# Boundary of output layers: second token tile handed on by single feature tiles, first slot's products between them

### Which function is being tuned?

```python
h = h + rms_norm(mix(rms_norm(h, pre_gain)) @ w_out, post_gain)
n2 = rms_norm(h, next_pre_gain)
u = n2 @ w_next          # first projection of the next sublayer
def rms_norm(x, g):
    return x * rsqrt(mean(x * x, -1) + EPS) * g
```

### What does the change do?

For the second token tile, VectorE multiplies by the gain in two halves and adds the residual in pieces of 128, 128, 256, 256 and 256 features, with the second half of the gain product and the first four low parts between the pieces. The residual's count so ends at 9 instead of 8. TensorE turns the second tile one feature tile at a time: the first four ahead of the slot, the others between the slot's products, one behind each of the first four feature tiles. Each feature tile's four products with the high part are issued when its high part is there, and its two products with the low part behind them. Feature tiles `kt` and `kt + 4` share a PSUM bank (in the diff layer neighbours do, as before). ScalarE counts each high part by itself. The three warming products between the first and second tile's turns are gone. Only the waits' counts change elsewhere.

```diff
+        def turned_slot(s0, pair, hi, lo, pre):
+            for kt in range(KT):
+                nc.tensor.wait_ge(S("xhi_" + pre), kt + 1)
+                for t in range(2):
+                    for n, w in enumerate((whi, wlo)):
+                        nc.tensor.matmul(PS[pair][:, t, 0:SEQ], w[:, s0 % 4, kt, t * P:t * P + P], hi[:, kt],
+                                         start=kt == 0 and n == 0, stop=False)
+                nc.tensor.wait_ge(S("xlo_" + pre), kt + 1)
+                for t in range(2):
+                    ins = nc.tensor.matmul(PS[pair][:, t, 0:SEQ], whi[:, s0 % 4, kt, t * P:t * P + P], lo[:, kt],
+                                           start=False, stop=kt == KT - 1)
+                turn_second(pre, kt + 4)
+            return ins
...
+        TAG_OF = {"mlp": "postmix", "ret": "postmlp", "ffn0": "postret", "diff": "postffn0", "ffn1": "postdiff"}
+        H_SECOND = (5, 6, 7, 7, 8, 8, 9, 9)
...
                 pair_in(u0, it, body // 2)
-                feature_slot(s0, u0 % 2, hi, lo, ready=ready if j == 0 else None, pace=pace).then_inc(slot_done, 1)
                 if pre and j == 0:
+                    turned_slot(s0, u0 % 2, hi, lo, pre).then_inc(slot_done, 1)
                     pe_spread(pre)
+                else:
+                    feature_slot(s0, u0 % 2, hi, lo, ready=ready if j == 0 else None).then_inc(slot_done, 1)
...
+        def turn_place(pre, kt):
+            if pre == "diff":
+                return kt // 2, kt % 2 * SEQ
+            return kt % 4, kt // 4 * SEQ
+        def turn(pre, kt, c):
+            bank, at = turn_place(pre, kt)
+            return nc.tensor.transpose(AUX[bank][:, at + c * P:at + c * P + P], ht[:, c, kt * P:kt * P + P], ident)
+        def turn_second(pre, kt):
+            if kt >= KT:
+                return
+            if pre != "diff" and kt >= 4:
+                nc.tensor.wait_ge(S("xlo_" + pre), kt - 3)
+            nc.tensor.wait_ge(S("h_" + TAG_OF[pre]), H_SECOND[kt])
+            ins = turn(pre, kt, 1)
+            if kt < 4 if pre != "diff" else kt % 2 == 0:
+                ins.then_inc(S("turn_" + pre), 1)
+            else:
+                is_full(ins, f"turn_{pre}{turn_place(pre, kt)[0]}")
         def pe_turn(pe, tag, pre):
-            banks = [fill(f"turn_{pre}{b}") for b in range(4)]
-            for c in range(2):
-                for b in range(4):
-                    pe.wait_ge(S("h_" + tag), 4 * c + b + 1)
-                    for q in range(2):
-                        kt = 2 * b + q
-                        ins = nc.tensor.transpose(banks[b][:, q * SEQ + c * P:q * SEQ + c * P + P],
-                                                  ht[:, c, kt * P:kt * P + P], ident)
-                    if c:
-                        is_full(ins, f"turn_{pre}{b}")
-                if c == 0:
-                    keep_warm(LAYER_OF[pre], 3)
+            for b in range(4):
+                fill(f"turn_{pre}{b}")
+            for kt in range(KT):
+                if kt % 2 == 0:
+                    pe.wait_ge(S("h_" + tag), kt // 2 + 1)
+                turn(pre, kt, 0)
+            for kt in range(4):
+                turn_second(pre, kt)
+        def after_turn(eng, pre, kt):
+            bank = turn_place(pre, kt)[0]
+            if pre != "diff" and kt < 4:
+                eng.wait_ge(S("turn_" + pre), kt + 1)
+            else:
+                full(eng, f"turn_{pre}{bank}")
+        def turned_tile(pre, kt):
+            bank, at = turn_place(pre, kt)
+            return AUX[bank][:, at:at + SEQ]
...
-                sp.wait_ge(S("h_postffn1"), 6 + 2 * n)
+                sp.wait_ge(S("h_postffn1"), 7 + 2 * n)
...
-                k = full(act, f"turn_{pre}{b}")
-                for q in range(2):
-                    kt = 2 * b + q
-                    ins = nc.scalar.activation(xhi[:, kt, 0:SEQ], k[:, q * SEQ:q * SEQ + SEQ], ACT.Copy,
-                                               scale=pcol(PRE_GAIN[pre], kt))
-                ins.then_inc(S("xhi_" + pre), 1)
+            for kt in range(KT):
+                after_turn(act, pre, kt)
+                nc.scalar.activation(xhi[:, kt, 0:SEQ], turned_tile(pre, kt), ACT.Copy, scale=pcol(PRE_GAIN[pre], kt))\
+                    .then_inc(S("xhi_" + pre), 1)
...
+            def gained(u, c, lo, hi, base):
+                return nc.vector.tensor_tensor(yt[:, c, base + lo:base + hi], PS[u % 2][:, c, lo:hi],
+                                               gp[:, base + lo:base + hi], ALU.mult)
+            def residual(c, lo, hi):
+                nc.vector.scalar_tensor_tensor(ht[:, c, lo:hi], yt[:, c, lo:hi], rc[:, c:c + 1], ht[:, c, lo:hi],
+                                               ALU.mult, ALU.add).then_inc(S("h_" + tag), 1)
+            def low(kt):
+                dve.wait_ge(S("xhi_" + pre), kt // 2 * 2 + 2 if pre == "diff" else kt + 1)
+                nc.vector.scalar_tensor_tensor(xlo[:, kt, 0:SEQ], turned_tile(pre, kt), pcol(PRE_GAIN[pre], kt),
+                                               xhi[:, kt, 0:SEQ].bitcast(F32), ALU.mult, ALU.subtract)\
+                    .then_inc(S("xlo_" + pre), 1)
             for j in range(count):
                 s = FIRST[name] + j
                 half, g = part_of(name, j)
                 u = pair_first[name] + half
                 if g == group - 1:
-                    a = slice(half * 512, half * 512 + 512)
+                    base = half * 512
                     if half == 0:
                         dve.wait_ge(S("gain_" + tag), 16)
                         dve.wait_ge(S("ht_in"), 16)
-                    for c in range(2):
-                        dve.wait_ge(S("ss_" + tag), 2 * half + c + 1)
-                        ins = nc.vector.tensor_tensor(yt[:, c, a], PS[u % 2][:, c], gp[:, a], ALU.mult)
-                        if c:
-                            ins.then_inc(pair_free[u % 2], 1)
-                            pair_done(dve, u)
-                        else:
-                            own.link(ins)
-                        if half:
-                            dve.wait_ge(S("root_" + tag), c + 1)
-                            own.link(nc.vector.reciprocal(rc[:, c:c + 1], rc[:, c:c + 1]))
-                            for b in range(4):
-                                f = slice(256 * b, 256 * b + 256)
-                                nc.vector.scalar_tensor_tensor(ht[:, c, f], yt[:, c, f], rc[:, c:c + 1], ht[:, c, f],
-                                                               ALU.mult, ALU.add).then_inc(S("h_" + tag), 1)
+                    dve.wait_ge(S("ss_" + tag), 2 * half + 1)
+                    own.link(gained(u, 0, 0, 512, base))
+                    if half:
+                        dve.wait_ge(S("root_" + tag), 1)
+                        own.link(nc.vector.reciprocal(rc[:, 0:1], rc[:, 0:1]))
+                        for b in range(4):
+                            residual(0, 256 * b, 256 * b + 256)
+                    dve.wait_ge(S("ss_" + tag), 2 * half + 2)
+                    if half == 0:
+                        gained(u, 1, 0, 512, base).then_inc(pair_free[u % 2], 1)
+                        pair_done(dve, u)
+                    else:
+                        gained(u, 1, 0, 256, base)
+                        dve.wait_ge(S("root_" + tag), 2)
+                        own.link(nc.vector.reciprocal(rc[:, 1:2], rc[:, 1:2]))
+                        residual(1, 0, 128)
+                        residual(1, 128, 256)
+                        residual(1, 256, 512)
+                        gained(u, 1, 256, 512, base).then_inc(pair_free[u % 2], 1)
+                        pair_done(dve, u)
+                        for b in (2, 3):
+                            if pre:
+                                low(2 * b - 4)
+                                low(2 * b - 3)
+                            residual(1, 256 * b, 256 * b + 256)
...
+            for kt in range(4, KT):
+                low(kt)
...
                         if i == 0 and c == 0:
+                            pe.wait_ge(S("xhi_diff"), kt + 1)
+                            for n, w in enumerate((whi, wlo)):
+                                nc.tensor.matmul(PS[u % 2][:, 0, 0:NCOL], xh[:, kt, 0:P], w[:, s % 4, kt, 0:NCOL],
+                                                 start=kt == 0 and n == 0, stop=False)
                             pe.wait_ge(S("xlo_diff"), kt + 1)
-                        if name == "dv":
+                            nc.tensor.matmul(PS[u % 2][:, 0, 0:NCOL], xl[:, kt, 0:P], whi[:, s % 4, kt, 0:NCOL],
+                                             start=False, stop=kt == KT - 1)
+                            turn_second("diff", kt + 4)
+                        elif name == "dv":
```

More of the change, by code:

```diff
@@ L519, in mm3, with feature_slot @@
             return ins
-        def feature_slot(s0, pair, hi, lo, ready=None, pace=2):
+        def feature_slot(s0, pair, hi, lo, ready=None):
             T = hi.shape[-1]
```

(16 more changed lines are left out.)

### Where does the old version spend its time?

How to read it: one execution, slowest core, us unless ns; L and a number is a source line. 1 busy time by engine, 2 the same in 40 slices (tenths; PEclk the granted TensorE clock), 3 DMA queues, 4 the chain that set the end, 5 groups by cost and what they waited for, 6 DMA issues and landing times.

```text
span 1347.1 us, 24352 instructions
## 1 busy us (share of the span) xinstructions
PE 1319.4 (98%) x9515; PEld 1221.9 (91%) x9515; DVE 908.3 (67%) x1189; ACT 689.1 (51%) x989; POOL 118.7 (9%) x111
## 2 busy tenths in 40 slices
PE   8999999999999999999999999999999999999997
PEld 8997898999989899887999887999987998899986
DVE  6885773677656777545754455777855786899954
ACT  5555454532333644334434654766645567666652
POOL 0000142000000000000000000122300000134310
PEclk9999899999999999999999999999999999999999
DMA  7452332410036555555454445455564544455562
GB/s 280 165 184 94 119 133 67 154 63 2 31 116 213 174 186 187 187 187 188 157 203 156 140 160 188 160 180 180 182 230 160 184 142 154 142 182 182 186 229 97
DMA packets 30314, 213.01 MB, mean 158 GB/s; under 512 B 3489, under 2 KB 3617, under 8 KB 5153
## 3 DMA queue, kind: packets, MB, share of 16 engines
q1 hardware_dynamic: 29088, 206.72, 44.3%
q0 software_dynamic: 1152, 5.24, 1.2%
HBM read 210.90 MB, written 1.05 MB: 157 GB/s over the span
## 4 chain that ended last, share of the span: by engine, by line
PE 87%; DVE 7%; ACT 4%; DMA 1%; issue 1%; DVEq 0%; SPq 0%; ACTq 0%
PE lin L518 53%; PE lin L597 19%; PE aux L2313 2%; DVE wlo L499 2%; PE aux L2327 2%; PE aux L2325 1%; PE lin L2610 1%; ACT whi L492 1%; PE aux L2457 1%; PE aux L2203 1%; DMA raw<-in_stream 1%; DVE ht L1334 1%; ACT lm L1169 1%; PE aux L2275 1%; DVE yt L1323 0%
## 5 line engine op out<-in xcount | busy, mean ns | idle before, releaser
L499 DVE TENSOR_TENSOR wlo<-raw,whi 128x2048 fp32r<-128x2048 f32 x187 | 434.9, 2329 | 199.1 <-ACT whi L492 198.6
L518 PE MATMUL lin<-xhi,whi 128*128 128x256 f32 (+1 forms) x1648 | 470.9, 286 | 1.4 <-DVE xlo L1345 1.4
L492 ACT CAST whi<-raw 128x2048 fp32r<-128x2048 f32 x193 | 367.0, 1905 | 197.5 <-DMA raw<-in_stream 166.5
L518 PE MATMUL lin<-xlo,whi 128*128 128x256 f32 (+1 forms) x1648 | 466.2, 283 | 0.0
L518 PE MATMUL lin<-xhi,wlo 128*128 128x256 f32 (+1 forms) x1648 | 463.7, 281 | 0.0
L518 PEld LDWEIGHTS lin<-xhi,whi 128*128 128x128 f32 x1648 | 310.1, 188 | 4.2 <-issue 2.6
L518 PEld LDWEIGHTS lin<-xhi,wlo 128*128 128x128 f32 x1648 | 312.2, 189 | 0.0
L518 PEld LDWEIGHTS lin<-xlo,whi 128*128 128x128 f32 x1648 | 310.8, 189 | 0.4
L518 PE MATMUL lin<-whi,xhi 128*128 128x256 f32 (+1 forms) x344 | 99.3, 289 | 0.6 <-DVE xlo L1345 0.4
L518 PE MATMUL lin<-wlo,xhi 128*128 128x256 f32 (+1 forms) x344 | 96.6, 281 | 0.0
L518 PE MATMUL lin<-whi,xlo 128*128 128x256 f32 (+1 forms) x344 | 96.2, 280 | 0.0
(11 more groups left out here) (418 smaller groups left out, 2022.2 us busy)
## 6 DMA issues: line engine op xcount, KB each, us to landing
raw<-in_stream SPq DMA_DIRECT2D x193, 1024.0 KB, 4.9
gp<-in_gains POOLq DMA_DIRECT2D x6, 512.0 KB, 3.9
c<-in_const SPq DMA_DIRECT2D x1, 1652.0 KB, 16.7
h<-in_x SPq DMA_DIRECT2D x2, 544.0 KB, 4.1
c<-in_const POOLq DMA_DIRECT2D x1, 1024.0 KB, 5.2
ht<-in_xtok POOLq DMA_DIRECT2D x1, 1024.0 KB, 9.6
out<-ht SPq DMA_DIRECT2D x1, 512.0 KB, 2.6
out<-ht SPq DMA_DIRECT2D x2, 256.0 KB, 2.2
```

Source lines behind the costliest of these rows:

```text
L492: nc.scalar.copy(whi[:, s0 % 4], raw[:, s0 % 4]).then_inc(hi_ready, 1)
L499: nc.vector.tensor_tensor(wlo[:, s0 % 4], raw[:, s0 % 4], whi[:, s0 % 4].bitcast(F32), ALU.subtract).then_inc(lo_ready, 1)
L518: ins = nc.tensor.matmul(out, a, b, start=start and n == 0, stop=stop and n == 2)
```

### How long did it take before?

| what | value |
|---|---|
| median of 3 runs | 1349.1 us (1346.13 to 1349.24) |
| the profiled execution | 1348.92 us, span 1347.1 us |
| granted TensorE clock, mean | 0.997 |
| TensorE, busy | 1319.4 us (98%) |
| VectorE, busy | 908.3 us (67%) |
| ScalarE, busy | 689.1 us (51%) |
| chain that ended last | PE 87%, DVE 7%, ACT 4% |

### Faster or slower?

The edit hardly moved the run time (+0.37%).

| what | before | changed |
|---|---|---|
| median | 1349.14 us (1346.13 to 1349.25, 6 runs) | 1353.78 us (1352.36 to 1355.50, 6 runs) |
| ratio, with 95% interval | | 1.0037 [1.0026, 1.0048] |
| the profiled execution | 1348.92 us, span 1347.1 us | 1355.50 us, span 1353.7 us |
| granted TensorE clock, mean | 0.997 | 0.992 |
| TensorE / VectorE / ScalarE busy | 1319.4 / 908.3 / 689.1 us | 1320.6 / 930.8 / 690.4 us |

What follows compares the result with a forecast made beforehand. At boundaries TensorE was taken to have only the hand-over to do, 4.2 us each, 21 of 1347 over five. Later spreads (0.8) and the last gain piece (0.2) added about 1 us to 1349.1: forecast 1349.9, likely 1345.5 to 1352.5.

Steps and rivals of the forecast that it cites:

- Products 1.4 us earlier, then mostly given back: First slot at a boundary: products start 1.4 us earlier; 0.8 idling and 0.7 of turns leave its end near 457.6, not 457.84.
- The spread 0.2 us later at four boundaries: Behind the slot, the spread waits for the row root and goes out about 0.2 us later at four boundaries: 0.8 us.
- For the diff layer I expect no change: At the diff layer's boundary the change was expected to cost and gain nothing.
- the slower way: Three warming products dropped: granted clock halved over a 5.75 us slot, five times, 1378 us; slower by over 0.3% had 0.08.
- The last output layer, 0.2 us: At the last output layer, an extra gain piece was to cost 0.2 us.

### Why was the prediction wrong?

The forecast was 1349.9 us, within 0.3% of before; the kernel took 1353.78, above the stated range of 1345.5 to 1352.5. The main cause is the order of the hand-over: the start of the first slot was brought forward, but the row root (the root of each token's mean square, for the norm), which needs ScalarE after the last high part, was pushed back, and it is the root that lets TensorE go on. The new order costs 3.1 us by the two traces, 1.8 of them at one boundary; there a part is the turns, not the root. That alone gives 1352.3 us, just inside the range. The rest, about 1.5 us of the median and 3.6 us of the profiled run, goes with a lower granted clock of TensorE. In the profiled run it lies where the code is the same; for the median it is put down to the clock, not shown apart.

**Products 1.4 us earlier, then mostly given back: right in the end, with terms off.** The step said that the next layer's first slot would start 2.8 us after the output layer's last product, stall 0.8 us for turn 4 (TensorE's transpose of the second tile's fifth feature tile), take 0.7 us more for four turns, and end 0.2 us earlier than before. It started 2.6 us after, turn 4 then waited 0.4 us for the second tile's fourth residual piece, and each later turn took 0.11 to 0.12 us, not 0.17. The slot's last product ended 9.7 us after the second tile's square, which is the 457.6 that was forecast. The forecast's own terms give 457.95 (450.7, 5.75, 0.8 and 0.7), so that this figure came out right is in part luck.

**The spread 0.2 us later at four boundaries: right.** The spread is TensorE's four products that lay the row factor over the partitions. The sum was high part, two squares, root and reciprocal, behind turn 7. At the first boundary's spread TensorE sits idle for 0.47 us, until VectorE's reciprocal and the small instruction behind it are done. The spread starts 0.19 to 0.24 us later at mlp, ret, ffn0 and ffn1, and the products behind it 0.28 to 0.32 us later, as it then takes 0.68 us instead of 0.60. The cause is shown by moving: with only the first tile's square brought forward between the fourth and fifth high part, the spread came 0.6 us sooner at the first two boundaries and its wait was gone. In all the kernel took 1350.33 us instead of 1353.78, and 1347.81 with the warming products (filler between the two tiles' turns) put back too.

**"For the diff layer I expect no change": this is the step that failed in the sum.** It looked at the slot's products only. The chain of waits of before, across that boundary, would have shown that the root had no slack:

```profile
1034.56 3.03 ACT xhi L753 x8
1037.59 2.08 ACT yt L757 x4
...
1039.70 0.30 ACT rcol L759
...
1040.03 0.17 DVE rcol L1350
1040.19 2.20 DVE wlo L499
...
1042.43 5.92 PE lin L518 x48
```

The last high part (L753) ends at 1037.59, the squares and root at 1040.00, the reciprocal (L1350) is followed by the second slot's low part of the weights (L499) in VectorE's order, and that low part is what lets the second slot start at 1042.43. VectorE makes it behind the reciprocal, so whatever delays the last high part delays the second slot. The root cost time there even before the change: in the old order with the first tile's square early this boundary took 18.26 us instead of 18.78, and the other four as long as before. The changed kernel:

```profile
1042.81 0.84 ACT xhi L805 x2
1043.65 2.08 ACT yt L808 x4
...
1045.76 0.31 ACT rcol L810
...
1046.08 0.17 DVE rcol L1418
1046.25 2.20 DVE wlo L499
...
1048.49 5.97 PE lin L518 x48
```

The high part ends at 1043.65, 8.5 us after the second tile's square instead of 6.9, and the second slot starts 13.35 us after it instead of 11.73. With the old order put back at this boundary alone it took 18.80 us from the first token tile's square to the spread instead of 20.56 (18.78 before), and the kernel 1351.4 us. Two causes are in the 1.8 us. With the square early and the warming products back it was 19.57: 1.0 us was the root; the other 0.8 us is put down, by the chain of waits, to the turns and high parts that now come between the products of a half slot with only 24 of them. So at this boundary the failed step also left out that turn 7 and a pair of high parts, which share a bank, hold back a short run of products.

**The clock: it stood at nothing in the sum, and as the slower way it had the wrong place and size.** That way, 1378 us, was a slot at half clock at each of the five boundaries, for want of the three warming products. In the changed kernel's profile the granted clock was 1.00 at all boundaries, and half (1.2 of 2.4 GHz) in a stretch of code that the change does not touch; columns are stretch, length, busy us (instructions) of PE, PEld, DVE, ACT and POOL, then clock, DMA share and GB/s:

```profile
392.00:396.00 4.00, 4.00 (x15) 3.27 (x15) 3.37 (x6) 1.33 (x3) 0.00 (x0) 0.75 0.75 252
396.00:400.00 4.00, 4.00 (x17) 3.35 (x17) 2.45 (x4) 2.91 (x3) 0.73 (x2) 0.50 0.03 12
```

Before, the same stretches:

```profile
392.00:396.00 4.00, 4.00 (x24) 3.33 (x23) 3.54 (x6) 1.86 (x3) 0.00 (x0) 1.00 0.75 262
396.00:400.00 4.00, 4.00 (x36) 4.00 (x36) 2.79 (x4) 2.43 (x2) 1.23 (x2) 1.00 0.16 27
```

TensorE's timeline has 16 short products there, before and then changed:

```profile
391.12 3.71 PE L2467 MATMUL aux<-rstd,c 8*128 8x256 f32 x16
...
391.78 5.07 PE L2535 MATMUL aux<-rstd,c 8*128 8x256 f32 x16
```

From their first to the next product it took 5.00 us instead of 3.65, and TensorE came to the first boundary 3.6 us later, 0.7 of which it had lost already at 391 us (the clock was 0.61 from 120 to 124 us, where before had 1.00).

The mean clock over all runs goes with the warming products. The changed kernel had 0.9926 and a mean time of 1353.9 us over 13 runs; before had 0.995 and 1349.1 us over 47 runs. Kernels with the three warming products put back had 0.9945 (changed order) and 0.9953 (square early as well), the one with the square early and without them 0.993, the changed one with the old order and these products at one boundary alone 0.9936. Two of these kernels differ in nothing but the products: 0.9945 over 10 runs with them and 0.9926 over 13 without. The single runs overlap (0.992 to 0.996 and 0.991 to 0.995), and so do the ratios to before (1.0025 [1.0014, 1.0036] and 1.0038 [1.0025, 1.0051]).

With the square early and no warming products the profile, of the slowest of ten executions, had half-clock stretches in the first slots of ffn0, diff and ffn1, and none with them: the ffn0 hand-over took 13.83 us against 12.31. But the changed kernel, without them as well, had full clock in every first slot in both its profiles, so their absence is not enough by itself. The Trainium skill, page "TensorE: Matmul & The Clock Gate", section "A second HAM failure mode: psum-queue depth-cycling", tells of another kernel in which frequent short idle times of TensorE between groups of products made the clock go back and forth. The three first slots fit it, with a clock of 0.57 from 844 to 848 us; the same order of turns and products at full clock in the changed kernel's profiles does not.

The stretch near 395 us, ahead of every boundary, has no such wait ahead of it: TensorE was busy for 4.00 of the 4 us in every row above. It is there in the changed kernel's two profiles, with the old order put back at the diff boundary alone (0.52 from 392 to 396 us) and with the square early (0.66 from 396 to 400 us). It is absent from before and from the two kernels with all warming products back. But the old order with the first tile's square early has it too (0.57 from 396 to 400 us), and that kernel kept its warming products. So their absence does not cause it alone, and how the 1.5 us is shared between the missing products and chance stays open.

**The last output layer, 0.2 us: right.** From the last layer's first square to the end it measured 8.61 us instead of 8.44, with the second half of the gain product between the last residual pieces.

### What carries over to other kernels?

Starting a stage earlier by handing it finer pieces moves the last piece later; look for everything that stands behind the last piece on each engine, here ScalarE's squares and a reciprocal ahead of a weight conversion in VectorE's order, and give that work an earlier place first. With one square moved into a wait and the three warming products put back, the new order cost nothing (ratio 0.9998 [0.9987, 1.0009]). It gained nothing either: the old order with the same square moved had 0.9983 [0.9974, 0.9993]. When the same pattern occurs at several places, read the chain of waits at each: the one that differed in what followed the reciprocal paid more than the other four together. Where a change of this size (4.6 us) is timed, a mean clock that differs by 0.002 counts: over 47 runs of the kernel before, 0.001 less went with about 0.8 us more (1347.5 us at 0.997, 1350.8 at 0.993). So compare marks in the two traces as well as medians.

### What did the runs show of the hardware?

- Single stretches at half clock come and go between kernels whose code there is the same: of eight profiles, five have one near 395 us. One of 6.8 us cost 2.9 us (3.6 us of delay at the first boundary, less the 0.7 already lost at 391 us).
- In the changed order with the first tile's square early the clock fell within first slots (0.57 from 844 to 848 us), and did not with the three warming products put back ahead of them (1.00 at the same boundary), in one profile each. Without these products and without the early square it did not fall there either, in two profiles.
- VectorE's pieces follow each other at 0.40 us for 256 columns, and three pieces of 128, 128 and 256 columns took 1.01 us together, of which the last 0.48, so 0.27 for each of 128 (half of 1.01 less 0.48): half the columns saved a third of the time.
